# A two-layer streaming encoder on eight cores: attention moved behind the other mixer branches, a new pacing table, sample rows with the first unit, gated first loads

## The edit

Six edits. (1) In M the convolution and pooling branches are emitted before attention, which now comes last. (2) In the F spans virtual time advances by TensorE durations alone; in paced M spans the first quarter of the work (`FA`) is laid over the first 0.66 of the span (`UPS`) and the rest over the remainder; M's span ends at 0.88 instead of 0.85 of the stage. (3) The sample unit goes with unit 0. (4) The sample states are packed by the host as rows, loaded as rows and transposed on TensorE; before they were loaded element by element. (5) The first unit's input goes into the `cc` buffers, eight of 256 KB, in place of the ring `io` of three. (6) Other loads than the mixer weights wait for the transposes of the first unit's input (`gate`).

```diff
-VM = 0.85
+VM = 0.88
+    FA = 0.25
+    UPS = 0.66
@@ _analyse
+            for j in o.get("after", ()):
+                add(j, "raw")
@@ _virtual
-            tot = sum(o["dur"] for o in g) + 1e-9
+            lead = any(o["prio"] == 1 for o in g)
+            wt = [o["dur"] if o["eng"] == "pe" or not lead else 0.0 for o in g]
+            tot = sum(wt) + 1e-9
             acc = 0.0
-            for o in g:
-                o["vt"] = v0 + (v1 - v0) * acc / tot
-                acc += o["dur"]
+            for o, w in zip(g, wt):
+                f = acc / tot
+                if o["paced"]:
+                    f = f / self.FA * self.UPS if f < self.FA else self.UPS + (f - self.FA) / (1.0 - self.FA) * (1.0 - self.UPS)
+                o["vt"] = v0 + (v1 - v0) * f
+                acc += w
@@ setup_load, wload (all but the mixer weights), tables, states, unit inputs
-                S.dma("sp", ..., "d_" + key, writes=[key])
+                S.dma("sp", ..., "d_" + key, writes=[key], after=gate)
@@ load_unit
-                            si = ring("io", 3)
-                            st, sk = io[si], ("io", si)
+                            if un["i"] == 0:
+                                si = f"c{tb}{half}"
+                                st, sk = cc[tb][:, half, :], (("cc", tb), half)
+                            else:
+                                si = ring("io", 3)
+                                st, sk = io[si], ("io", si)
...
+                            if un["i"] == 0 and tb == 3 and half == 1:
+                                gate.append(len(S.ops) - 1)
@@ stage_M, sample states
-                        S.dma(... in_=ck[l] ...); S.dma(... in_=cv[l] ...)
+                        S.dma("sp", lambda e, si=si: e.dma_start(out=io[si][:, 0:512], in_=st_m[l]), ..., after=gate)
...
+                            e.transpose(out=b[:, 128:132], in_=io[si][0:4, 256:384], identity=ident[0:4, 0:4])
+                            return e.transpose(out=b[:, 256:286], in_=io[si][0:30, 384:512], identity=ident[0:30, 0:30])
...
+                        VC(sst[:, 0:4], b[:, 128:132], [bk], ["sst"], 4, psum=True)
+                        VC(sst[:, 4:34], b[:, 256:286], [bk], ["sst"], 30, psum=True)
@@ stage_M, order of the branches
+                (convolution branch, pooling branch, as before but for the sample's pp <- sst)
                 (attention)
-                (convolution branch, pooling branch)
-                        S.dma(... out=pp[:, hf, 13:15], in_=st_conv[l][...].rearrange("t p -> p t"), ...)
-                        S.dma(... out=pp[:, hf, 0:15], in_=st_pool[l][...].rearrange("t p -> p t"), ...)
@@ stage_F, sample states
-                    for t_ in range(2):
-                        S.dma(... out=fh[:, t_]..., in_=st_ffn[l][t_].rearrange("(j p) -> p j", p=128), ...)
+                    S.dma("sp", lambda e, si=si: e.dma_start(out=io[si][0:88, 0:128], in_=st_ffn[l]), ..., after=gate)
+                    (one transpose on TensorE, one copy to fh)
@@ members
-                return [uns[7], uns[8]] if u == 7 else [uns[u]]
+                return [uns[0], uns[8]] if u == 0 else [uns[u]]
```

More of the change, by code:

```diff
@@ L67, in op, with dma @@
                              prio=self.prio, stage=self.stage, span=self.span, paced=self.paced))
-    def dma(self, eng, fn, semkey, reads=(), writes=(), is_output=False, nbytes=65536):
+    def dma(self, eng, fn, semkey, reads=(), writes=(), is_output=False, nbytes=65536, after=()):
         issue = 1.0 if eng == "pool" else 0.1
-        self.ops.append(dict(kind="dma", eng=eng, fn=fn, semkey=semkey, reads=list(reads), writes=list(writes),
+        self.ops.append(dict(kind="dma", eng=eng, fn=fn, semkey=semkey, reads=list(reads), writes=list(writes), after=tuple(after),
                              dur=issue, nbytes=nbytes, is_output=is_output, prio=self.prio, stage=self.stage, span=self.span, paced=self.paced))
@@ L432, in build_program @@
     x_s = din("x_s", (1, DEC_SEQ, D))
[L433 to L437, removed]
+    st_m = din("st_m", (DEPTH, 128, 512))
+    st_ffn = din("st_ffn", (DEPTH, 88, 128))
     wm_d = din("wm", (DEPTH * NMT, 128, 2048))
@@ L513, in build_program @@
         fhalo = [sb(f"fhalo{l}", (128, 2, 2, NJ)) for l in range(DEPTH)]
+        sst = sb("sst", (128, 34))
         fhalos = sb("fhalos", (128, 2, 2, NJ))
@@ L537, in emit @@
             cnt = {}
+            gate = []
             def ring(name, n):
@@ L592, in setup_load @@
             def setup_load(key, dst_ap, src_ap, eng="sp"):
-                S.dma(eng, lambda e, o=dst_ap, i=src_ap: e.dma_start(out=o, in_=i), "d_" + key, writes=[key])
+                S.dma(eng, lambda e, o=dst_ap, i=src_ap: e.dma_start(out=o, in_=i), "d_" + key, writes=[key], after=gate)
             setup_load("ident", ident[:], ident_d)
@@ L632, in wload @@
                     converted.add(ik)
-                    S.dma("pool", lambda e: e.dma_start(out=t[:, 0:n], in_=src[idx]), semk, writes=[key], nbytes=n * 128 * 4)
+                    S.dma("pool", lambda e: e.dma_start(out=t[:, 0:n], in_=src[idx]), semk, writes=[key], nbytes=n * 128 * 4, after=gate if kind != "m" else ())
                     S.dma("sp", lambda e: e.dma_start(out=img[idx], in_=t[:, 0:n]), semk + "s", reads=[key], writes=[ik], nbytes=n * 128 * 2)
@@ L684, in load_unit @@
                         for half in range(2):
-                            si = ring("io", 3)
-                            st, sk = io[si], ("io", si)
+                            if un["i"] == 0:
[4 more added lines that the diff above has]
+                                st, sk = io[si], ("io", si)
                             S.dma("sp", lambda e, st=st, src=src, r0=sg["t0"] + tb * 128, nt=nt, half=half: e.dma_start(out=st[0:nt, 0:512], in_=src[r0:r0 + nt, half * 512:half * 512 + 512]),
-                                  f"d_io{si}", writes=[sk], nbytes=nt * 2048)
+                                  f"d_io{si}", writes=[sk], nbytes=nt * 2048, after=gate)
                             b, bk = bankM()
@@ L721, in stage_M @@
                             t0, n, c0 = sg["t0"], sg["n"], sg["c0"]
-                            S.dma("sp", lambda e, t0=t0, n=n: e.dma_start(out=tabc[:, 0:n], in_=tab_p[0][:, t0:t0 + n]), "d_tabc", writes=["tabc"], nbytes=n * 512)
-                            S.dma("sp", lambda e, t0=t0, n=n: e.dma_start(out=tabs[:, 0:n], in_=tab_p[1][:, t0:t0 + n]), "d_tabs", writes=["tabs"], nbytes=n * 512)
+                            S.dma("sp", lambda e, t0=t0, n=n: e.dma_start(out=tabc[:, 0:n], in_=tab_p[0][:, t0:t0 + n]), "d_tabc", writes=["tabc"], nbytes=n * 512, after=gate)
+                            S.dma("sp", lambda e, t0=t0, n=n: e.dma_start(out=tabs[:, 0:n], in_=tab_p[1][:, t0:t0 + n]), "d_tabs", writes=["tabs"], nbytes=n * 512, after=gate)
                 else:
@@ L732, in stage_M, with sfn @@
                         si = ring("io", 3)
-                        S.dma("sp", lambda e, si=si: e.dma_start(out=io[si][:, 0:128], in_=ck[l]), f"d_io{si}", writes=[("io", si)])
-                        S.dma("sp", lambda e, si=si: e.dma_start(out=io[si][:, 128:256], in_=cv[l]), f"d_io{si}", writes=[("io", si)])
+                        S.dma("sp", lambda e, si=si: e.dma_start(out=io[si][:, 0:512], in_=st_m[l]), f"d_io{si}", writes=[("io", si)], nbytes=262144, after=gate)
                         b, bk = bankM()
-                        S.op("pe", lambda e, b=b, si=si: e.transpose(out=b[:, 0:128], in_=io[si][:, 0:128], identity=ident[:, :]),
-                             reads=[("io", si), "ident"], writes=[bk], dur=0.3)
+                        def sfn(e, b=b, si=si):
+                            e.transpose(out=b[:, 0:128], in_=io[si][:, 0:128], identity=ident[:, :])
+                            e.transpose(out=b[:, 128:132], in_=io[si][0:4, 256:384], identity=ident[0:4, 0:4])
+                            return e.transpose(out=b[:, 256:286], in_=io[si][0:30, 384:512], identity=ident[0:30, 0:30])
+                        S.op("pe", sfn, reads=[("io", si), "ident"], writes=[bk], dur=0.5)
                         A(kTs[:, 0:128], b[:, 0:128], AF.Copy, [bk], ["kTs"], 128)
+                        VC(sst[:, 0:4], b[:, 128:132], [bk], ["sst"], 4, psum=True)
+                        VC(sst[:, 4:34], b[:, 256:286], [bk], ["sst"], 30, psum=True)
                         VC(vtms[:, 0, :], io[si][:, 128:256], [("io", si)], ["vtms"], 128)
@@ L836, in stage_M @@
                        [bk, ("u" + sf, 0), ("u" + sf, 1)], [("mix" + sf, 4), ("mix" + sf, 5)], 2 * nt, psum=True)
+                wcb, wcbk = yield ("m", l * NMT + 4)
+                wcc, wcck = yield ("m", l * NMT + 5)
+                wch, wchk = yield ("m", l * NMT + 6)
+                assert len(segs) == 1
+                sg = segs[0]
+                n, c0 = sg["n"], sg["c0"]
+                first = (not sg["s"]) and sg["t0"] == 0
+                pk2 = [("pp", 0), ("pp", 1)]
+                nk2 = [("pp", 0), ("pp", 1)]
```

(112 more changed lines are left out.)

## The program it belongs to

```python
def trunk_layer(x, lp, pos0, past):
    z = rmsnorm(x, lp['g_mix']) @ lp['w_in']                    # (B, T, 2048)
    q, k, v, c_b, c_c, c_h, g_u, g_v, p_in = jnp.split(z, split_points(), axis=-1)
    o_attn = ...   # A: 64-query chunks, each reads 3 key chunks; softmax with sink; rotary on q, k
    o_conv = c_b * causal_dwconv(c_c * c_h, conv_past, lp['conv_w'])[0]        # B
    o_gmlp = u * (W_s @ layernorm(gelu(g_v)) + b)               # C, blocks of 128 positions
    o_pool = ...   # D: trailing means over 2/4/8/16 frames, minus the token, per-group linear
    x = x + concat([o_attn, o_conv, o_gmlp, o_pool]) @ lp['w_out']
    up, ffn_state = causal_dwconv(rmsnorm(x, lp['g_ffn']) @ lp['w_up'], ffn_past, lp['ffn_conv_w'])
    gate, val = jnp.split(up, 2, axis=-1)
    return x + (silu(gate) * val) @ lp['w_down'], ...
# two layers, D_MODEL 1024, D_FF 2816; prompt rows start without history, sample rows take it from
# cache_attn_k/v, state_conv, state_pool, state_ffn_conv; all new states are outputs too
```

## Where the time went without the edit

| | |
|---|---|
| time, median of 3 runs | 3463.34 us (3458.59 to 3466.28) |
| profiled execution: own time | 3453.72 us |
| profiled execution: span of the slowest core | 3452.2 us |
| TensorE busy (PE) | 2982.0 us, 86% |
| VectorE (DVE), ScalarE (ACT), GpSimd (POOL) busy | 60%, 53%, 37% |
| mean granted TensorE clock, core 0 | 0.949 |
| DMA packets, all; under 512 B | 188534; 49314 |
| chain of waits, by engine | PE 55%, DVE 17%, issue 9%, ACT 9%, DMA 4%, POOL 4% |

### Profiler output for the unedited kernel

One profiled execution on the slowest core, in us unless ns is written; L12 is line 12 of the kernel. 1 busy time (PEld: TensorE's weight loads), 2 busy tenths in 40 slices (PEclk: granted clock), 3 DMA queues, 4 the chain that ended last, 5 costly groups with the idle time before them and its releaser, 6 DMA issues.

```text
span 3452.2 us, 57144 instructions; the slowest of 8 cores (3439.2 to 3452.2 us)
## 1 busy us (share of the span) xinstructions
PE 2982.0 (86%) x15812; PEld 1376.6 (40%) x15812; DVE 2088.2 (60%) x4470; ACT 1815.0 (53%) x3561; POOL 1284.5 (37%) x1481
## 2 busy tenths in 40 slices
PE   2688789787898898989899898999899898888997
PEld 1233334333344343434444343444444344443443
DVE  1485374752757657474765757485866747647573
ACT  1364273642736646473655647373745737537372
POOL 0244153441433415243442515242442425514362
PEclk9799999898999999999999999999999898998998
DMA  8567756677345343434445343435444242342443
GB/s 170 126 153 172 188 138 171 154 193 189 117 140 173 93 151 110 143 100 147 156 126 178 111 146 115 137 114 155 154 130 151 95 131 93 104 119 77 117 153 101
DMA packets 188534, 473.75 MB, mean 137 GB/s; under 512 B 49314, under 2 KB 52160, under 8 KB 188096
## 3 DMA queue, kind: packets, MB, share of 16 engines
q1 hardware_dynamic: 173504, 422.51, 38.7%
q0 software_dynamic: 14720, 47.59, 8.7%
HBM read 452.48 MB, written 65.12 MB: 150 GB/s over the span
## 4 chain that ended last, share of the span: by engine, by line
PE 55%; DVE 17%; issue 9%; ACT 9%; DMA 4%; POOL 4%; SPq 1%; DVEq 0%; ACTq 0%; POOLq 0%
PE psb L585 54%; DVE cc L573 4%; ACT L562 2%; ACT cc L562 2%; POOL scr L576 2%; DVE scr L570 2%; DVE hnM L573 1%; DVE scr L573 1%; DMA wsF<-wd 1%; DMA y_p<-scr 1%; DVE Pn L889 1%; SPq L687 1%; POOL cc L576 1%; ACT ct L562 1%; DMA im_d<-wsF 1%
## 5 line engine op out<-in xcount | busy, mean ns | idle before, releaser
L585 PE MATMUL psb<-hnF,wsF 128*128 128x512 bf16 x5632 | 1359.8, 393 | 74.8 <-DVE fhalo L579 20.1
L573 DVE SCALAR_TENSOR_TENSOR cc<-psb,coltS,cc 128x510 f32<-128x510 f32 (+3 forms) x1188 | 807.0, 689 | 294.4 <-ACT ct L562 123.6
L585 PEld LDWEIGHTS psb<-hnF,wsF 128*128 128x128 bf16 x5632 | 545.8, 100 | 754.6 <-issue 195.0
L585 PE MATMUL psb<-act,wsF 128*128 128x512 bf16 x2816 | 637.5, 386 | 43.0 <-DMA wsF<-wd 15.4
L562 ACT ACTIVATE cc<-psb,coltS 128x512 f32<-128x512 f32 (+1 forms) x792 | 497.1, 640 | 324.5 <-PE psb L585 315.2
L576 POOL TENSOR_TENSOR cc<-cc,ct 128x511 f32<-128x511 f32 (+1 forms) x396 | 464.1, 1172 | 373.7 <-DVE fhalo L579 211.5
L576 POOL TENSOR_TENSOR act<-cc 128x512 bf16<-128x512 f32 x352 | 457.0, 1304 | 276.0 <-ACT cc L562 224.7
L570 DVE TENSOR_TENSOR xT<-psb,xT 128x512 f32<-128x512 f32 (+1 forms) x288 | 179.1, 633 | 573.0 <-PE psb L585 571.7
L585 PE MATMUL psb<-hnM,wsM 128*128 128x512 bf16 x1664 | 411.1, 394 | 57.6 <-DVE scr L751 14.3
L576 POOL TENSOR_TENSOR cc<-cc,hcon 128x4 f32<-128x4 f32 x264 | 58.3, 221 | 1054.5 <-DVE fhalo L579 873.5
L585 PEld LDWEIGHTS psb<-act,wsF 128*128 128x128 bf16 x2816 | 274.9, 99 | 382.6 <-issue 71.6
(11 more groups left out here) (149 smaller groups left out, 2561.8 us busy)
## 6 DMA issues: line engine op xcount, KB each, us to landing
wsF<-im_u SPq DMA_DIRECT2D x308, 512.0 KB, 3.7
wsM<-im_m SPq DMA_DIRECT2D x168, 512.0 KB, 4.0
wsF<-im_d SPq DMA_DIRECT2D x224, 352.0 KB, 3.0
wsF<-wu POOLq DMA_DIRECT2D x44, 512.0 KB, 9.4
im_u<-wsF SPq DMA_DIRECT2D x44, 512.0 KB, 8.0
io<-x_p SPq DMA_DIRECT2D x64, 256.0 KB, 5.4
y_p<-scr SPq DMA_DIRECT2D x64, 256.0 KB, 3.5
wsM<-wm POOLq DMA_DIRECT2D x24, 512.0 KB, 8.2
```

The lines of the kernel that those rows point to most:

```text
L573: V(lambda e: e.scalar_tensor_tensor(out=out, in0=in0, scalar=scalar, in1=in1, op0=op0, op1=op1), reads, writes, n, "stt", psum)
L585: ins = e.matmul(o, lhsT=l_, rhs=r_, start=st, stop=sp_)
```

## Forecast, written ahead of the run

It took loads to bound the start and DMA the weight-converting stages. Terms: -40 start, +20 first stage, -113 sample at the end, +50 sample beside units 0 and 1, -22 order and pacing = -105, rounded to 3355 us (3285 to 3425).

## Timing with the edit

Change in run time: -6.9%.

The changed kernel takes 3225.12 us (median; 3223.00 to 3226.17), the kernel before beside it 3464.81 us. The ratio is 0.9312, with a 95% interval of 0.9291 to 0.9333: about 240 us faster, more than twice the forecast of 108 and outside its range of 3285 to 3425. Some executions of either kernel are longer, with a die at a lower granted clock (3511.17 us for the changed kernel): medians include them, ranges and ratios leave them out.

What follows compares the result with a forecast made beforehand.

Steps and rivals of the forecast that it cites:

- I allow 1.5 us a stage, 22 us: All stages: new order and pacing move mixer work into the down projection, removing some short TensorE waits; -22 us.
- The start, -40 us: Kernel start: state rows, eight input buffers and gated loads end the first input's transposes some 40 us sooner.
- The sample's move: Sample work moved from the last stages to units 0 and 1: -113 us there, +20 and +50 us given back.
- 113 us saved at the end: Last stages: three with sample work lose 31 us each, 93 in all, plus 20 for the last F stage.
- 70 given back at the start: Sample work reappearing early: 20 us in the first stage, 50 us beside units 0 and 1.
- the 20 forecast: First stage, with nothing beside it: the sample's mixer work joins it and costs about 20 us.
- in place of 50: Weight-converting stages beside units 0 and 1: DMA is the limit, TensorE has room, so sample work costs 50 us.
- The way to a slower kernel: Mixer squeezed late, next F waits for attention: 10 us in each of fifteen stages, 3530 us; chance of slower 0.07.

## Afterwards

### Why the prediction was wrong

The direction was right and the size was not. The main cause of the measured gain is the new order of the mixer together with the new pacing: these two alone, put into the kernel before, took it from 3456.7 to 3256.0 us, 200.7 of the gain. The states as rows, the input buffers and the gate added 8.3 us (the intervals with and without them overlap), and the sample's move 22.6. The 8 us that are left are the difference between the kernel before of the two measurements (3464.8 and 3456.7). The prediction had it the other way round: 22 us for order and pacing, 40 for the earlier start, 43 net for the sample's move.

**The step that failed: "I allow 1.5 us a stage, 22 us".** It sized the gain of the order and the pacing from two rows of a list of TensorE's waits, where each row was small and the causes were scattered; they measured 200.7 us. The mechanism (mixer work moves into the down projection) was right; the term was mis-sized. A middle stage (the fifth to the twelfth of sixteen) became 195.4 - 182.8 = 12.6 us shorter, 7.2 us by less idle time of TensorE (16.0 to 8.8) and 5.4 us by a shorter busy time, with the granted clock at 0.99 instead of 0.97; the prediction had no term for the second. The rows that would have shown it are windows within a stage. In the seventh stage before, TensorE idled in the up projection, where VectorE and ScalarE were busy 17 to 18 us of 20 at times, and ran the down projection alone, with VectorE at 8.60 and 3.73 us of 20 and GpSimd at none. After, all softmax work of that stage lies beside the down projection, and TensorE idles 3.6 us in it in place of 18.1. The sum of the idle time, 16 us in each of the eight middle stages, was the room; the list of single waits hid it. The Trainium skill says in "Perfetto Trace Analysis", section "Optimization Strategy", that where the most-contended engine changes over time, interleaving those regimes can help; the traces agree, with the 12.6 us.

Order and pacing need each other. With the other edits in, the old pacing and attention last, the kernel took 3405.9 us, and in the stage looked at the mixer still ended before the down projection; with the new pacing and attention in its old place, 3339.5 us; with both, 3225.1. Fewer ScalarE table loads (122 to 79 in eight stages) are not the reason: with the old order there were 75 and the stage still took 190.8 us, and with all engines' durations in the feed-forward's virtual time there were 129 and it took 191.6. Within the pacing, counting the feed-forward stage's virtual time by TensorE alone and the bend (the first quarter of the mixer laid over 0.66 of its span) are worth 93 and 54 us alone and 181 together. Why the old order loses 8 us a stage under the new pacing stays open. There too softmax lies beside the down projection in the stage looked at, but TensorE is busy only 14.96 and 16.54 us of 20 in its windows.

**The start, -40 us, came to little.** The forecast took the end of the first input's transposes, 40 us sooner, for the end of the wait. They did end about 54 us sooner (27 instead of 81 us). But with the sample still at the end and the order and pacing in, the states as rows, the input buffers and the gate left the end of the first stage where it was (413.6 without them, 417.2 with them) and saved 8.3 us in all. The wait moved: the chain then stood 27.65 us at a load released by the gate, and 15 us at mixer weights. Which of the three edits is to blame was not taken apart.

**The sample's move was sized well in part.** The forecast had 113 us saved at the end and 70 given back at the start, a net of 43; against the kernel with only this move undone, 85.9 were saved at the end and 62.5 given back, a net of 23 (29 by the ratios). Of what was given back, the first mixer stage took 205.4 - 181.5 = 23.9 us, near the 20 forecast, and the stages after it 38.6 in place of 50. The saving was smaller because under the new pacing a stage with sample work cost only about 202 - 182 = 20 us more than one without, in place of the 31 read before the change.

**The way to a slower kernel did not come.** It supposed that attention's chain, squeezed to the end of the stage, would hold the next feed-forward stage. In the seventh stage it does not: the last matmul of the mixer's output projection starts at 1609.7 us, beside the down projection, whose own last one starts at 1617.3; the first one of the next feed-forward stage starts at 1617.9, and TensorE is busy 20.00 and 19.97 us of 20 in the last two windows.

### What to carry to other kernels

Where two streams of work are interleaved, look at the busy time of every engine by phase before costing a new interleaving: an engine that is full in one phase and idle in the next is the room, even if every single wait is short (at most 3.2 us in the rows read here). A pacing measured in the wrong unit (all engines' time instead of the time of the engine that leads) can put all of the filler into one phase; the order of the filler then hardly matters until that is mended. An early load that ends sooner only counts if what comes next on the chain is ready sooner too: here a gated load and the weights were not, though the gate was not tried by itself.

### What the runs showed of the hardware

Not expected: the same 7150 matmuls in eight stages took 1435 us of TensorE's busy time before and 1392 after, while no matmul was changed. The granted clock went from 0.97 to 0.99; in the seventh stage, before, the clock of 1500 to 1520 us was 0.83, a mean of the two levels 1.2 and 2.4 GHz, in a window where TensorE was busy 16.47 of 20 us. Gaps and clock go together over the eight stages: four kernels that idle 14 to 18 us a stage have 0.97 (the one before, and those with the pacing undone, the order undone, and F's time by all engines), two that idle 8.8 us have 0.99. So the closed gaps seem to have paid twice. That is not shown by a run of its own, and single windows don't follow it: the emptiest one of the seventh stage (1520 to 1540 us, 14.76 us busy) has a clock of 1.00.
